# Latent attention: the score products of a pair's two heads in the two column halves of the matrix array

### What does this kernel compute?

```
q = (cq @ mla_w_uq)...; k = concat(ckv @ mla_w_uk, k_rope)     # 16 heads, 192 columns each
s = einsum(q, k) * scale                                       # masked causally
p = exp(s - max(s)) / sum(...)
o = p @ v
```

### What was edited?

The mask, the scores, the maximum and the exponential of an MLA pair go to the first 256 columns of the bank alone: head 2p in TOP, head 2p+1 in LOW. Each head's product uses the 64 columns of qT that belong to it.

```diff
-                        parts = [(rows, slice(0, SEQ), S[rows, j * SEQ:(j + 1) * SEQ], 0) for j, rows in enumerate((TOP, LOW))]
+                        parts = [(slice(0, P), slice(0, SEQ), S[:, 0:SEQ], 0)]
...
-                        for j, rows in enumerate((TOP, LOW)):
-                            nc.vector.tensor_reduce(mx[rows, 0:1], S[rows, j * SEQ:(j + 1) * SEQ], AXX, ALU.max)
+                        nc.vector.tensor_reduce(mx[:, 0:1], S[:, 0:SEQ], AXX, ALU.max)
...
-                    mm(S[:, 0:SEQ], identb[:], maskb[:], start=True, stop=False)
-                    mm(S[:, SEQ:2 * SEQ], identb[:], maskb[:], start=False, stop=False)
                     if job["which"] == "nsa":
+                        mm(S[:, 0:SEQ], identb[:], maskb[:], start=True, stop=False)
+                        mm(S[:, SEQ:2 * SEQ], identb[:], maskb[:], start=False, stop=False)
...
                     else:
+                        for rows in (TOP, LOW):
+                            mm(S[rows, 0:SEQ], identb[:, rows], maskb[:], start=True, stop=False)
                         for c in range(2):
-                            ins = mm(S[:, :], qT[:, c, :], kT_m[:, job["p"] % 2, c, :, :].rearrange("p h n -> p (h n)"), start=False, stop=c == 1)
+                            for j, rows in enumerate((TOP, LOW)):
+                                ins = mm(S[rows, 0:SEQ], qT[:, c, rows], kT_m[:, job["p"] % 2, c, j, :], start=False, stop=c == 1)
```

### What did one profiled run look like?

The page is one execution under the profiler, slowest core; times in us unless marked ns, Lnnn a source line. Parts: engine busy times, 40 slices in busy tenths (PEclk is TensorE's granted clock), DMA queues, the critical chain, the costliest instruction groups (busy, mean ns, idle before and its releaser), DMA issues.

```text
span 1015.3 us, 11001 instructions; the slowest of 8 cores (1007.2 to 1015.3 us)
## 1 busy us (share of the span) xinstructions
PE 865.8 (85%) x4110; PEld 415.6 (41%) x4110; DVE 289.4 (29%) x556; ACT 251.4 (25%) x559; POOL 115.0 (11%) x207
## 2 busy tenths in 40 slices
PE   5759999999999989999999999976767666667676
PEld 3436667766766545566534444311111111111111
DVE  5515344342423224555434322211111111111000
ACT  4223333343333334343323321110000000000000
POOL 6710002230100233222200000000000000000000
PEclk9779999999999999999999999999999999999999
DMA  9599999899999999968999999999999999999997
GB/s 268 164 277 308 302 270 321 280 327 325 327 328 295 293 315 328 318 228 294 288 337 314 338 323 334 323 336 325 326 334 331 331 330 327 334 322 337 321 343 253
DMA packets 91664, 314.12 MB, mean 309 GB/s; under 512 B 10335, under 2 KB 10591, under 8 KB 91547
## 3 DMA queue, kind: packets, MB, share of 16 engines
q1 hardware_dynamic: 91531, 312.89, 94.6%
q10 hardware_dynamic: 80, 0.52, 0.2%
HBM read 313.11 MB, written 0.26 MB: 309 GB/s over the span
## 4 chain that ended last, share of the span: by engine, by line
PE 54%; DMA 39%; POOLq 2%; POOL 1%; issue 1%; DVE 1%; SPq 1%; ACT 1%; DVEq 0%
PE ps L1552 23%; DMA more_raw<-w_half 19%; DMA whi_raw<-w_half 8%; PE ps L1542 7%; DMA raw<-w_half 7%; PE ps L1543 7%; PE ps L1544 7%; DMA raw<-w_shared 5%; PE ps L1658 4%; PE ps L1524 3%; POOLq L1382 2%; PE ps L1693 2%; POOL x_sq L1413 1%; POOL x_sq L1410 0%; SPq L841 0%
## 5 line engine op out<-in xcount | busy, mean ns | idle before, releaser
L1552 PE MATMUL ps<-more_raw,hS 128*64 128x512 f32 x432 | 117.1, 620 | 49.8 <-DMA more_raw<-w_half 49.1
L1542 PE MATMUL ps<-whi,xT_hi 128*128 128x384 f32 (+2 forms) x320 | 124.0, 387 | 7.6 <-DVE wlo L1096 6.7
L1544 PE MATMUL ps<-whi,xT_lo 128*128 128x384 f32 (+2 forms) x320 | 119.0, 372 | 0.0
L1096 DVE TENSOR_TENSOR wlo<-raw,whi 128x1024 fp32r<-128x1024 f32 (+2 forms) x68 | 77.0, 1137 | 109.6 <-ACT whi L858 109.5
L858 ACT ACTIVATE tmp<-ps 64x512 f32<-64x512 f32 (+2 forms) x71 | 33.3, 469 | 287.6 <-PE ps L1552 286.9
L858 ACT ACTIVATE whi<-raw 128x1024 fp32r<-128x1024 f32 (+2 forms) x68 | 64.7, 954 | 110.1 <-DMA raw<-w_shared 106.1
L1543 PE MATMUL ps<-wlo,xT_hi 128*128 128x384 f32 (+2 forms) x232 | 86.8, 374 | 0.0
L1552 PE MATMUL ps<-raw,xS 128*64 128x384 f32 (+2 forms) x328 | 72.1, 556 | 13.6 <-DVE xT_lo L1112 13.6
L1542 PEld LDWEIGHTS ps<-whi,xT_hi 128*128 128x128 f32 x320 | 62.0, 194 | 45.1 <-issue 22.3
L1552 PEld LDWEIGHTS ps<-more_raw,hS 128*64 128x64 f32 x432 | 22.2, 135 | 140.7 <-DMA more_raw<-w_half 118.3
L1544 PEld LDWEIGHTS ps<-whi,xT_lo 128*128 128x128 f32 x320 | 62.0, 194 | 6.8
(11 more groups left out here) (254 smaller groups left out, 1092.1 us busy)
## 6 DMA issues: line engine op xcount, KB each, us to landing
more_raw<-w_half SPq DMA_DIRECT2D x152, 512.0 KB, 19.2
raw<-w_shared SPq DMA_DIRECT2D x112, 512.0 KB, 9.3
more_raw<-w_shared SPq DMA_DIRECT2D x109, 512.0 KB, 10.0
raw<-w_shared SPq DMA_DIRECT2D x80, 384.0 KB, 10.0
raw<-w_half SPq DMA_DIRECT2D x54, 512.0 KB, 18.7
whi_raw<-w_half SPq DMA_DIRECT2D x45, 512.0 KB, 18.9
more_raw<-w_shared SPq DMA_DIRECT2D x32, 384.0 KB, 9.5
whi_raw<-w_shared SPq DMA_DIRECT2D x15, 512.0 KB, 13.4
```

The source lines that it names most:

```text
L1096: nc.vector.tensor_tensor(raw_of(u, wlo), raw_of(u, raw), hi_of(u).bitcast(F32), ALU.subtract).then_inc(sem["lo"], 1)
L1542: nc.tensor.matmul(dst, x_hi, w_hi, start=first and not (shared and t), stop=False, skip_group_check=shared)
L1544: ins = nc.tensor.matmul(dst, x_lo, w_hi, start=False, stop=last, skip_group_check=shared)
L1552: ins = nc.tensor.matmul(dst, x, w_hi, start=c0 + c < 2, stop=c0 + c >= tile.chunks - 2, skip_group_check=True)
```

### How long did it take before?

| what | us |
| --- | --- |
| median of 3 runs | 1020.77 (1019.82 to 1021.36) |
| the profiled execution's own time | 1017.15 |
| its span, slowest core (core 5) | 1015.3 |
| spans of the 8 cores | 1007.2 to 1015.3 |

### Faster or slower?

Run time went down by 0.79%.

The changed kernel takes 1012.5 us (median of 4 runs, 1010.09 to 1013.68), the kernel before 1020.3 us (median of 4, 1018.91 to 1021.36). The ratio is 0.9921, with a 95% interval of 0.9899 to 0.9944: 0.8% faster, 7.8 us by the medians (5.7 to 10.3 us by the interval). The forecast was 1012.4 us with a range of 1010.0 to 1020.5.

What follows compares the result with a forecast made beforehand. TensorE was taken to bound the MLA score stage, holding back transfers. Eight pairs at 1.00 us plus 0.4 us for one maximum gave 8.4 us, so 1020.8 - 8.4 = 1012.4 us, range 1010.0 to 1020.5.

Steps and rivals of the forecast that it cites:

- What bounds the stage: MLA score steps, 390 to 516 us: TensorE is the bound and holds back transfers, which have 15.1 us idle to give.
- The score step: TensorE, eight pairs: two half-array masks and eight half-array passes save 1.00 us a pair, 8.0 us in all (6.4 to 9.6).
- the entry price into half-array work: About 0.14 to 0.15 us that a block pays once where TensorE goes from full-array to half-array products.
- the lower estimate: Score step at the least 0.98 us: masks side by side 0.115, eight passes 0.86, no once-paid piece; before, 2.04 us.
- the rival in which the switching price goes entirely: Half-array neighbours spare score steps and the blocks behind them the once-paid piece: 9.6 + 0.4 = 10.0 us, 1010.8 us; chance 0.25.
- Weight loads: Score steps: eight float32 loads replace four, but lie beside the other half's products and cost nothing.
- The rival that exposed them: Score-step weight loads precede their passes uncovered: 3.29 us a step, 10 us slower in all, 1030.8 us; chance 0.06.
- VectorE and ScalarE: 128-partition maximum and exponential last as long as 64-partition ones; savings covered except 0.4 us behind the eighth score step.
- the gain is to arrive whole: End of the kernel: all 8.4 us saved reach it, as they lie under the stage's 15.1 us of idle DMA time.
- The first rival: Transfers do not follow: TensorE finishes the stage earlier, then waits for transfers that did not start earlier; chance 0.10.
- a partial form: Only transfers of the pairs from the third on gain: 6.4 us, 1014.4 us; within the rival of chance 0.10.
- The whole form, no change: No transfers gain from TensorE's shorter score steps: 1020.8 us; within the rival of chance 0.10.

### Why was the prediction right, and where it was off?

**What bounds the stage.** It held. TensorE was busy in all but 0.47 us of the stage before, and shortening its work moved the transfers: 290 to 310 GB/s, a DMA share from 0.88 to 0.96.

**The score step.** The mechanism was right and the size too small. The prediction took 1.00 us a pair, the middle between 0.80 and 1.20, since it could not say whether the entry price into half-array work would come back with the change from bf16 to float32. It did not: the step measured 0.97 us, where the lower estimate was 0.98, and the block behind it lost 0.14 us. That is 1.21 us for each of the first seven pairs. For the eighth it is 1.06 us, as TensorE waits for the key behind it in any case, and the 0.42 us of the maximum come on top. From the first score step to the transposes of the compressed key, core 5 took 516.81 - 391.97 = 124.84 us before and takes 504.61 - 389.76 = 114.85 us now. The saving is 10.0 us, and the pieces give it: 8.51 + 1.06 + 0.42 = 9.99 us. It is the number of the rival in which the switching price goes entirely (chance 0.25), and on TensorE that rival is what happened.

**Weight loads.** Costing them at nothing held: 64 loads of 136 ns went by inside passes 0.109 us apart, in the shadow of the other half's products. The Trainium skill, "TensorEngine Tiling (Array Packing)", section Restrictions, has column tiling without the fast weight load. The rows that the prediction set beside this rule, 133 ns for 60 columns and 190 ns for 128, do not bear it out by themselves, since a fixed part in each load would look the same. Two other pairs of rows agree with it. The masks' loads in bf16 took 106 ns for 64 columns of half the array, where they took 98 ns for all 128. Core 5 after the change:

```profile
L1657 PEld LDWEIGHTS ps<-masks x16: 106/106/110, 389.2 to 501.0; 128*64 128x64 bf16 x16
```

And in float32 the new loads of 64 columns took 136 ns, where 96 columns of the full array took 126 ns (mean, before):

```profile
L1524 PEld LDWEIGHTS ps<-tables,km 128*96 128x96 f32 x56 | 5.5, 126 | 9.4 <-issue 8.7 <-ACT qT L858 0.7
```

So the new loads are slow for their size, and hidden here. Whether the rule is the reason, in float32 above all, no run here shows. The rival that exposed them, at 3.29 us a step, did not occur.

**VectorE and ScalarE.** The widths cost nothing, as was assumed, and the gain stayed off the path but for the one place. There the prediction gave 0.42 us, and 0.42 us is what the path from the scores to the key lost, as shown above. The wait itself shrank by 0.27 us only, because the half-array passes that TensorE does meanwhile lost their 0.14 us.

**The transfers.** The step "the gain is to arrive whole" is the one that missed. The part behind the stage was to keep its length and only begin sooner. The medians can't show it, as their interval reaches to 10.3 us; the traces do. Behind the product with the compressed key, each of the 8 cores took longer than before, by 1.4 to 5.1 us, 3.6 us in the mean. So of TensorE's 10.0 us, 6.4 us in the mean reached the end of a core (4.8 to 8.6). The spans of the 8 cores are 7.3 us shorter in the mean, and 0.9 us of that is the earlier start of the stage, which is one execution against another.

Where the rest went can be followed load by load. In both traces SyncE issues the same 637 transfers in the same order, all but the last two of them loads, so each load can be set beside itself. The table counts times from the first score product of each core and gives the mean of the 8 cores, with the least and the most of a core in brackets. The last column is the time from the issue of a load to its landing: it is short when a load finds the transfer engines idle, and long when it stands in a queue.

| loads (counted from 0) | issued before, us | issued earlier by, us | landed earlier by, us | issue to landing, before and after, us |
| --- | --- | --- | --- | --- |
| 259 to 268 | 3 to 18 | 1.1 | 0.0 (-2.3 to 2.1) | 8.7, 9.8 |
| 283 to 287 | 46 to 52 | 3.5 | 2.9 (2.0 to 4.0) | 5.4, 6.1 |
| 290 to 296 | 63 to 71 | 4.8 | 4.7 (4.2 to 5.1) | 5.2, 5.3 |
| 312 to 318 | 99 to 107 | 7.2 | 7.3 (6.8 to 7.7) | 7.1, 7.0 |
| 332 to 338 | 123 to 131 | 9.8 | 7.5 (6.3 to 8.8) | 14.9, 17.2 |
| 432 to 443 | 279 to 299 | 7.2 | 7.3 (5.3 to 8.7) | 19.5, 19.4 |
| 620 to 634 | 578 to 602 | 6.3 | 6.2 (4.6 to 7.5) | 18.5, 18.7 |

In the first 18 us the transfers are full, and loads issued 1.1 us earlier land no earlier. But that gain is not lost. Some 50 us later the queue has run down, a load lands 5 us after its issue, and by 63 to 71 us the loads land as much earlier as TensorE stands ahead, the first two pairs included. From about 107 us on the queue fills up again, in both kernels. Six pairs have given their 7.3 us by then, and the landings stay at that. The seventh and the eighth pair, which stand at 106 and 120 us, still bring the issues forward (9.8 us), but those loads only wait longer, 17.2 us in place of 14.9. What the two pairs gave is 1.22 + 1.06 + 0.42 = 2.7 us, and 10.0 - 2.7 = 7.3 us is the lead that the transfers have. TensorE keeps its gain (9.9 to 10.1 us on each of the 8 cores, 243 us after the first score product) until it catches up with the transfers, and from there on it has only their lead. On core 5 that point comes at 628.57 us, where it came at 657.90 us before, 29 us sooner, though TensorE is ahead by no more than 12.

The first rival, "the transfers do not follow", had 6.4 us for a partial form in which the last six pairs count and the first two don't. Its number lay near and six pairs did count, but they were the first six. Here the transfers, full at the start of the stage, made good what they had missed as soon as idle time followed; full again at its end, they could not. The whole form, no change, did not occur.

That the result came within 0.1 us of the forecast is luck. TensorE saved 10.0 us and not 8.4, and the end received 2 to 4 us less than TensorE saved. Besides, the median of the kernel before, from which the forecast counted down, went from 1020.8 to 1020.3 us with a fourth run. The sum's size for the pairs and its last step were both off, in opposite directions.

**What stays open.** The lead of the transfers shrinks once more in the late stage, from 7.3 to 6.2 us, and there the cores differ more. Each trace is of a single execution, and the runs of one kernel spread by 2.5 to 3.6 us, so whether this last 1 us belongs to the change can't be settled from them. That a longer queue or a later start of the full stage would let the last two pairs count is argued from the table, and not shown by an experiment.

### What carries over to other kernels?

Where a product uses only the diagonal blocks of what it computes, giving each block its own column half removes the waste, and also lets neighbours of the same shape stand together. Price such an edit with a block of the same shape elsewhere in the trace, and look at the block behind it as well. Ask then whether the transfers have idle time behind each place that gets faster: here what was gained ahead of the last idle time arrived, though the transfers were full at first, and what was gained behind it did not. The time from a load's issue to its landing shows which of the two holds: 5 us where the transfers had idle time, 15 to 19 us where they were full.

### What did the runs show of the hardware?

Going from full-array to half-array products costs 0.14 us here, once for each block (four passes of 512 columns in 1.00 us behind full-array work, in 0.86 us behind half-array work), and the change from bf16 masks to float32 scores inside half-array work costs nothing that shows (0.97 us for the step, where masks side by side and eight float32 passes were put at 0.98). Float32 passes with 64 stationary columns in alternating halves came every 0.109 us at 256 moving columns, while their loads took 136 ns each. A bf16 load took 106 ns for 64 columns of half the array and 98 ns for 128 columns of the full one. A maximum over 256 columns took 421 ns for 128 partitions and 422 ns for 64.
